# Merging the two products of the high weights into one 512-column matmul in the FFNs of a float32 network

## The edit

XTh and XTl become the two halves of one tile, so that for each k both lie side by side in 512 columns. In gate and up of the FFNs one matmul with the high weights goes over these 512 columns and fills a whole bank of PSUM; the matmul with the low weights adds into the first 256 columns of it. VectorE then adds the two halves with a reduction from PSUM to SBUF: gate before the silu, which now works in SBUF, and up before the product. Gate and up take two banks each instead of one. The other stages keep their three matmuls.

```diff
--- before.py
+++ after.py
@@ -227,8 +227,8 @@
 
         xs_ = sb("x_sb", [P, NT, DM])
         xn = sb("xn", [P, NT, DM])
-        XTh = sb("XTh", [P, KD, SEQ], FP32R)
-        XTl = sb("XTl", [P, KD, SEQ], FP32R)
+        XT = sb("XT", [P, KD, 2, SEQ], FP32R)
+        XTh, XTl = XT[:, :, 0, :], XT[:, :, 1, :]
         ident = sb("ident", [P, P])
         causal = sb("causal", [P, TRI])
         ident_r = sb("ident_r", [P, P], FP32R)
@@ -272,7 +272,7 @@
         var = sb("var", [P, NT])
         rstd = sb("rstd", [P, NT])
 
-        F_NAMES = "silu_done a_done ah_done al_done"
+        F_NAMES = "gate_summed silu_done up_summed a_done ah_done al_done"
         N_NAMES = "sq_done var_done rstd_done n_done t_done h_done l_done"
 
         F, S_N = sems("ffn", F_NAMES), sems("norm", N_NAMES)
@@ -374,6 +374,32 @@
             m.then_inc(block_used, 1)
             return m
 
+        def mul_pair(pe, o, hi, lo, k):
+
+            pe.matmul(o, hi, XT[:, k, :, :].rearrange("p a n -> p (a n)"), start=(k == 0), stop=False)
+            return pe.matmul(o[:, 0:SEQ], lo, XTh[:, k, :], start=False, stop=(k == KD - 1))
+
+        def mul_pairs(pe, n, banks, it=0):
+
+            s = n % SLOTS
+            wait_block(pe, n, it)
+            for c in range(2):
+                for k in range(KD):
+                    sl = slice(k * 2 * P + c * P, k * 2 * P + (c + 1) * P)
+                    m = mul_pair(pe, banks[:, c, :], whi[s][:, sl], wlo[s][:, sl], k)
+            m.then_inc(block_used, 1)
+
+        def mul_first_pairs(pe, n, norm, banks):
+
+            s = n % SLOTS
+            wait_block(pe, n)
+            for k in range(KD):
+                pe.wait_ge(*normed(norm, k))
+                for c in range(2):
+                    sl = slice(k * 2 * P + c * P, k * 2 * P + (c + 1) * P)
+                    m = mul_pair(pe, banks[:, c, :], whi[s][:, sl], wlo[s][:, sl], k)
+            m.then_inc(block_used, 1)
+
         def mul_first_features(pe, n, norm, banks=psG):
 
             s = n % SLOTS
@@ -418,22 +444,23 @@
         def flat(a):
             return a[:, :, :].rearrange("p c n -> p (c n)")
 
-        GATE, UP = psG[:, 0, :], psG[:, 1, :]
-        GATE0, UP0 = psD[:, 2:4, 0:SEQ], psS
+        GATE, UP = PS[:, 6:8, :], PS[:, 4:6, :]
+        GATE0 = PS[:, 2:4, :]
 
         def ffn_pe(pe, i, norm):
             n0, f0 = N[f"ffn{i}"], NFF * i
-            mul_first_features(pe, n0, norm, psD[:, 2:4, :])
-            mul_features(pe, n0 + 1, UP0)
-
-            mul_features(pe, n0 + 2, GATE)
-            mul_features(pe, n0 + 3, UP)
+            mul_first_pairs(pe, n0, norm, GATE0)
+            mul_pairs(pe, n0 + 1, UP)
+
+            mul_pairs(pe, n0 + 2, GATE)
+            pe.wait_ge(F["a_done"], f0 + 1)
+            mul_pairs(pe, n0 + 3, UP)
             pe.wait_ge(F["al_done"], f0 + 1)
             mul_out(pe, n0 + 4, 0, halves(A_T), True, False)
             with pe.Fori(1, NFF - 1) as j:
                 pe.wait_ge(F["a_done"], f0 + j + 1)
-                mul_features(pe, n0 + 2, GATE, j)
-                mul_features(pe, n0 + 3, UP, j)
+                mul_pairs(pe, n0 + 2, GATE, j)
+                mul_pairs(pe, n0 + 3, UP, j)
                 pe.wait_ge(F["al_done"], f0 + j + 1)
                 mul_out(pe, n0 + 4, j, halves(A_T), False, False)
             pe.wait_ge(F["al_done"], f0 + NFF)
@@ -442,9 +469,9 @@
         def ffn_act(act, i, at):
             n0, f0 = N[f"ffn{i}"], NFF * i
 
-            def silu(gate, out, ready):
-                act.wait_ge(block_used, ready)
-                act.activation(out, gate, ACT.Silu).then_inc(F["silu_done"], 1)
+            def silu(j):
+                act.wait_ge(F["gate_summed"], f0 + j + 1)
+                act.activation(flat(ff_s), flat(ff_s), ACT.Silu).then_inc(F["silu_done"], 1)
 
             def left_hi(j, a, free=None):
                 if free is not None:
@@ -453,18 +480,18 @@
                 act.activation(a, flat(ff_a), ACT.Copy).then_inc(F["ah_done"], 1)
 
             hi_upto(act, at, n0 + 2)
-            silu(GATE0, ff_s[:, :, :], n0 + 1)
+            silu(0)
             split_hi(act, n0 + 3)
             left_hi(0, aTh[:, :])
             for c in range(1, 3):
                 split_hi(act, n0 + 3 + c)
-            silu(GATE, flat(ff_s), n0 + 3)
+            silu(1)
             with act.Fori(1, NFF - 1) as j:
                 split_hi(act, n0 + 3, j)
                 left_hi(j, aTh[:, :], n0 + 2 + 3 * j)
                 for c in range(1, 3):
                     split_hi(act, n0 + 3 + c, j)
-                silu(GATE, flat(ff_s), n0 + 3 + 3 * j)
+                silu(j + 1)
             at.n = n0 + 3 * NFF
             left_hi(NFF - 1, A_LAST[0])
             hi_upto(act, at, at.n + 1)
@@ -472,30 +499,47 @@
         def ffn_dve(dve, i, at):
             n0, f0 = N[f"ffn{i}"], NFF * i
 
-            def gated(j, up, out, silu, ready, free=None):
+            def halves_of(banks):
+                return banks.rearrange("p c (h n) -> p c n h", h=2)
+
+            def gate_sum(j, gate, ready):
+
+                dve.wait_ge(block_used, ready)
+                dve.tensor_reduce(out=ff_s[:, :, :], in_=halves_of(gate), axis=AX.X, op=ALU.add)\
+                   .then_inc(F["gate_summed"], 1)
+
+            def gated(j, ready, free=None):
+
                 if free is not None:
                     dve.wait_ge(F["al_done"], free)
                 dve.wait_ge(block_used, ready)
+                dve.tensor_reduce(out=ff_a[:, :, :], in_=halves_of(UP), axis=AX.X, op=ALU.add)\
+                   .then_inc(F["up_summed"], 1)
                 dve.wait_ge(F["silu_done"], f0 + j + 1)
-                dve.tensor_tensor(out, up, silu, ALU.mult).then_inc(F["a_done"], 1)
+                dve.wait_ge(F["up_summed"], f0 + j + 1)
+                dve.tensor_tensor(flat(ff_a), flat(ff_a), flat(ff_s), ALU.mult).then_inc(F["a_done"], 1)
 
             def left_lo(j, hi, lo):
                 dve.wait_ge(F["ah_done"], f0 + j + 1)
                 dve.tensor_tensor(lo, flat(ff_a), hi.bitcast(FP32), ALU.subtract).then_inc(F["al_done"], 1)
 
+            lo_upto(dve, at, n0 + 1)
+            gate_sum(0, GATE0, n0 + 1)
             lo_upto(dve, at, n0 + 2)
-            gated(0, UP0, flat(ff_a), flat(ff_s), n0 + 2)
+            gated(0, n0 + 2)
             split_lo(dve, n0 + 3)
             left_lo(0, aTh[:, :], aTl[:, :])
-            for c in range(1, 3):
-                split_lo(dve, n0 + 3 + c)
-            gated(1, UP, flat(ff_a), flat(ff_s), n0 + 4, f0 + 1)
+            split_lo(dve, n0 + 4)
+            gate_sum(1, GATE, n0 + 3)
+            split_lo(dve, n0 + 5)
+            gated(1, n0 + 4, f0 + 1)
             with dve.Fori(1, NFF - 1) as j:
                 split_lo(dve, n0 + 3, j)
                 left_lo(j, aTh[:, :], aTl[:, :])
-                for c in range(1, 3):
-                    split_lo(dve, n0 + 3 + c, j)
-                gated(j + 1, UP, flat(ff_a), flat(ff_s), n0 + 4 + 3 * j, f0 + j + 1)
+                split_lo(dve, n0 + 4, j)
+                gate_sum(j + 1, GATE, n0 + 3 + 3 * j)
+                split_lo(dve, n0 + 5, j)
+                gated(j + 1, n0 + 4 + 3 * j, f0 + j + 1)
             at.n = n0 + 3 * NFF
             left_lo(NFF - 1, *A_LAST)
             lo_upto(dve, at, at.n + 1)
```

## What the kernel has to compute

```python
def swiglu(h, w_gate, w_up, w_down):
    return (jax.nn.silu(h @ w_gate) * (h @ w_up)) @ w_down

def first_block(x, ...):
    for i in range(DEPTH):                       # DEPTH = 2
        x = x + 0.5 * swiglu(rms_norm(x, norm_w[i, 0]), ffn_w_gate[i, 0], ffn_w_up[i, 0], ffn_w_down[i, 0])
        h = rms_norm(x, norm_w[i, 1])
        x = x + (mamba2_mixer(h, ...) if i % N_MIXERS == 0 else mla_mixer(h, ...))
        x = x + 0.5 * swiglu(rms_norm(x, norm_w[i, 2]), ffn_w_gate[i, 1], ffn_w_up[i, 1], ffn_w_down[i, 1])
    return x

def second_block(x, ...):
    ...
        a, u = jnp.split(h2 @ w_ffn_in[l], 2, axis=-1)
        f = (jax.nn.silu(a) * u) @ w_ffn_out[l]
        x = x + rmsnorm(f, g[3])
```

## The kernel as it stood

| | |
|---|---|
| device time, median of 3 | 1906.05 us (1903.0 to 1907.88) |
| span of the profiled execution | 1902.7 us |
| TensorE busy (PE) | 1811.7 us, 95% |
| VectorE busy (DVE) | 1032.0 us, 54% |
| ScalarE busy (ACT) | 861.5 us, 45% |
| moved from and to HBM | 156 GB/s over the span |

### Its profile

One profiled execution on the slowest core, in us unless ns is written; L12 is line 12 of the kernel. 1 busy time (PEld: TensorE's weight loads), 2 busy tenths in 40 slices (PEclk: granted clock), 3 DMA queues, 4 the chain that ended last, 5 costly groups with the idle time before them and its releaser, 6 DMA issues.

```text
span 1902.7 us, 28746 instructions
## 1 busy us (share of the span) xinstructions
PE 1811.7 (95%) x11747; PEld 1639.7 (86%) x11747; DVE 1032.0 (54%) x1178; ACT 861.5 (45%) x1049; POOL 80.3 (4%) x130
## 2 busy tenths in 40 slices
PE   8999999989999999998789999999997799989998
PEld 7999899877999899997679999987895697879997
DVE  4444696555544544446754444765447454564444
ACT  5334656644433343345534333654435444444433
POOL 0000001320000000000100000001000000000000
PEclk9999999989999999999799999999999899999999
DMA  7555464224555545545124555463552264445552
GB/s 234 192 177 179 142 192 134 89 89 155 164 189 177 188 150 190 178 164 165 50 83 146 187 176 174 152 199 130 177 181 89 89 199 155 162 134 182 195 178 88
DMA packets 212807, 298.38 MB, mean 157 GB/s; under 512 B 12341, under 2 KB 168570, under 8 KB 212730
## 3 DMA queue, kind: packets, MB, share of 16 engines
q1 hardware_dynamic: 212730, 297.30, 48.2%
HBM read 296.21 MB, written 1.05 MB: 156 GB/s over the span
## 4 chain that ended last, share of the span: by engine, by line
PE 88%; DVE 6%; ACT 4%; issue 1%; POOL 1%; DMA 0%; POOLq 0%; DVEq 0%; ACTq 0%
PE PS L371 14%; PE PS L373 14%; PE PS L372 14%; PE PS L313 12%; PE PS L315 11%; PE PS L314 11%; PE PS L598 1%; ACT whi L300 1%; DVE wlo L305 1%; PE PS L765 1%; PE PS L386 1%; PE PS L387 1%; PE PS L388 1%; DVE x_sb L529 1%; ACT xn L540 0%
## 5 line engine op out<-in xcount | busy, mean ns | idle before, releaser
L305 DVE TENSOR_TENSOR wlo<-raw,whi 128x2048 fp32r<-128x2048 f32 (+1 forms) x284 | 642.8, 2265 | 431.7 <-ACT whi L300 431.1
L300 ACT ACTIVATE whi<-raw 128x2048 fp32r<-128x2048 f32 (+1 forms) x284 | 536.1, 1889 | 430.8 <-PE PS L373 309.1
L371 PE MATMUL PS<-XTh,whi 128*128 128x256 f32 x2288 | 647.7, 283 | 1.2 <-DVE wlo L305 1.2
L373 PE MATMUL PS<-XTh,wlo 128*128 128x256 f32 x2288 | 647.1, 283 | 0.0
L372 PE MATMUL PS<-XTl,whi 128*128 128x256 f32 x2288 | 646.9, 283 | 0.0
L371 PEld LDWEIGHTS PS<-XTh,whi 128*128 128x128 f32 x2288 | 438.6, 192 | 3.7 <-DVE wlo L305 1.6
L372 PEld LDWEIGHTS PS<-XTl,whi 128*128 128x128 f32 x2288 | 438.6, 192 | 2.2
L373 PEld LDWEIGHTS PS<-XTh,wlo 128*128 128x128 f32 x2288 | 438.7, 192 | 0.0
L313 PE MATMUL PS<-whi,aTh 128*128 128x512 f32 x400 | 158.4, 396 | 0.0
L314 PE MATMUL PS<-wlo,aTh 128*128 128x512 f32 x400 | 158.2, 396 | 0.0
L315 PE MATMUL PS<-whi,aTl 128*128 128x512 f32 x400 | 158.2, 395 | 0.0
(11 more groups left out here) (351 smaller groups left out, 1973.2 us busy)
## 6 DMA issues: line engine op xcount, KB each, us to landing
raw<-in_w_in SPq DMA_DIRECT2D x112, 512.0 KB, 4.5
raw<-in_ffn_w_gate SPq DMA_DIRECT2D x88, 512.0 KB, 4.6
raw<-in_ffn_w_up SPq DMA_DIRECT2D x88, 512.0 KB, 4.6
raw<-in_ffn_w_down SPq DMA_DIRECT2D x88, 512.0 KB, 4.3
raw<-in_ssm_w_in SPq DMA_DIRECT2D x48, 512.0 KB, 4.5
raw<-in_w_ffn_in SPq DMA_DIRECT2D x44, 512.0 KB, 4.5
raw<-in_w_ffn_out SPq DMA_DIRECT2D x22, 512.0 KB, 4.2
raw<-in_ssm_w_out SPq DMA_DIRECT2D x16, 512.0 KB, 3.7
```

The lines of the kernel that those rows point to most:

```text
L300: act.activation(whi[s][:, 0:size], raw[s][:, 0:size], ACT.Copy).then_inc(hi_done, 1)
L305: dve.tensor_tensor(wlo[s][:, 0:size], raw[s][:, 0:size], whi[s][:, 0:size].bitcast(FP32), ALU.subtract).then_inc(lo_done, 1)
L371: pe.matmul(o, whi[s][:, sl], XTh[:, k, :], start=(k == 0), stop=False)
L373: m = pe.matmul(o, wlo[s][:, sl], XTh[:, k, :], start=False, stop=(k == KD - 1))
```

## A guess before measuring

The prediction took TensorE, busy 95% of the span, to bound the FFNs. 1,760 merges at 5.9 ns save 10.4 us, half a microsecond is given back for stage edges: 1906 - 10 = 1896 us, range 1886 to 1906.

## Measured

New time over old: 0.988, so faster.

The changed kernel takes 1881.03 us (median of 4 runs, 1880.16 to 1885.82) beside 1906.79 us for the kernel before (median of 4, one run more than in the table above). The ratio is 0.988, with a 95% interval of 0.9865 to 0.9894: 1.2% faster, by 20 to 26 us. The predicted direction was right; 1896 us and the range from 1886 us were not.

A forecast was written before the change was run, and what follows sets the result against it.

The forecast's parts named there:

- TensorE sets the time in the FFNs, and what a matmul costs is the distance between starts: FFN inner step: TensorE always busy; pitches of 119.5 ns (256 columns) and 233.1 ns (512) make 17.07 of 17.10 us.
- VectorE's two sums stay off the path: Gate and up: two sums of about 1.2 us a step fit idle time or the 5.6 us down projection.
- The half microsecond set aside: Edges between stages: half a microsecond of the 10.4 us saving given back.
- A merge saves 2 x 119.5 - 233.1 = 5.9 ns: FFN gate and up: each merge of two 256-column matmuls saves 5.9 ns; 1,760 merges save 10.4 us.
- The strongest way to slower: Gate and up: mixed widths or the wide matmul reading x lose 10 ns a pair, making 1924 us; slower given 0.10.

## Afterwards

### Why the time fell by 26 us where 10 were forecast

The question was what merging two 256-column matmuls over the same high weights into one of 512 columns does to an FFN in which TensorE is never idle. The forecast was 1896 us, with a range from 1886 to 1906; the kernel went from 1906.79 to 1881.03 us. The answer: each of the 1,760 merges removes one matmul with its weight load, and that is worth 12.5 ns, the part of it that the columns do not cover. Gate and up took 11.50 us a step for 32 groups before (359.4 ns each) and take 11.10 us after (346.9 ns each); 1,760 x 12.5 ns = 22.0 us of the 20 to 26 us measured. With the merge undone alone, and the new layout, banks, sums and waits kept, the kernel took 1905.47 us, 1.0003 times the time before (0.9993 to 1.0014). The merge is the whole gain.

Point by point:

- **TensorE sets the time in the FFNs, and what a matmul costs is the distance between starts.** Right. Before, 96 x 119.5 + 24 x 233.1 ns = 17.07 us accounted for a step of 17.10 us. After, a step of 16.70 us is busy throughout at a granted clock of 1.00, which is the level of 2.4 GHz, as the steps before were.
- **VectorE's two sums stay off the path.** Right. They take 1.22 us each and VectorE's busy time rises by 129.6 us. The product after the up sum ends 3.3 us before TensorE asks for it. Nothing is lost at the edges between stages: TensorE's idle time goes from 91.0 to 87.9 us. The half microsecond set aside for them was not needed.
- **A merge saves 2 x 119.5 - 233.1 = 5.9 ns.** This is the step that failed: the saving was mis-sized by half, 12.5 ns being measured. The price of the wide matmul, 233.1 ns, was read from the down projection, a stage that the change does not touch, and it makes a pair 233.1 + 119.5 = 352.6 ns, where 346.9 ns were measured. In gate and up wide matmuls in a row cost 227 ns: with the low weights' matmul widened as well, 64 of them took 14.53 us, 227.0 ns each. Then 2 x 119.5 - 227.0 = 12.0 ns, and 227.0 + 119.5 = 346.5 ns for a pair. Times 1,760, 12.0 ns would have given 21 us. Only the sum of the pair bears this out: its starts stand 231 ns apart from wide to narrow and 116 ns from narrow to wide, so neither of the two prices is seen by itself beside the other.
- **The strongest way to slower: narrow and wide matmuls side by side do not keep their pitches and lose 10 ns on each pair.** The loss did not happen: it would have made a pair longer than the 359.4 ns of the three matmuls before. That the pitches are not kept one by one is true, but their sum came out shorter.

What was missing was a price made of parts. Less their columns at 2.4 GHz (106.7 and 213.3 ns), a 256-column matmul of gate and up costs 119.5 - 106.7 = 12.8 ns more, and a wide one 227.0 - 213.3 = 13.7 ns. The two agree within 1 ns; the down projection's 233.1 - 213.3 = 19.8 ns stands out. That the same price did not fit both shapes was to be seen in the rows before the change, and it should have widened the range on the fast side: with about 13 ns for each matmul the forecast is 1906 - 1,760 x 0.013 = 1883 us. The trace of the kernel before also held the lower price for a wide matmul. In a projection with the transposed x as the stationary operand 95 intervals pass between these two starts, 226.9 ns each:

```profile
1565.56 0.40 PE L313 MATMUL PS<-whi,XTh 128*128 128x512 f32 x1
...
1587.12 0.39 PE L315 MATMUL PS<-whi,XTl 128*128 128x512 f32 x1
```

Other projections of that trace with x as the stationary operand stand at up to 232 ns.

The Trainium skill, in TensorE: Matmul & The Clock Gate, section "Wait — 56ns, not 53.3ns?", gives a fixed cost of about 2.5 ns for each matmul behind another once warm. This kernel's streams, fp32r with a new load for each matmul, show about 13 ns; the measurement decides here.

Why the down projection's wide matmuls cost 6 ns more stays open. With x in place of the down weights as the moving operand they stayed at 233 ns (kernel 1880.65 us). With its loops turned so that both row tiles follow each other they stayed at 233 ns too (1880.04 us). With x in place of the gated product as the stationary operand the second half of them fell to 226.7 ns, but the pairs of gate and up rose from 346.9 to 352.8 ns and the kernel to 1890.39 us. So it is neither the moving operand nor the order of tiles; it depends on the stationary side, or on something that shifts with it, and it can move to another part of the step.

### What to carry to other kernels

In a stream of matmuls that keeps TensorE busy, count matmuls as well as columns: two moving operands that share a stationary one and lie side by side can go in one matmul, and here each such merge gave 12.5 ns, 3.5% of the three-matmul group, against VectorE work that found its place in idle time. Price a new shape as its columns at the granted clock plus the fixed part read from the same stage, and check that the fixed part agrees between shapes; where it does not, as between gate/up and down here, give both as bounds of the range. Do not cut a matmul so small that its columns no longer cover a weight load: here the cut of one of 256 columns into two of 128 cost 112 ns, nine times what a merge gives.

### What the runs showed of the hardware

- A short matmul with its own weight load costs more than its columns. Cutting a 256-column matmul into two of 128 added 112 ns for each of 1,760 cuts (1881.03 to 2078.68 us), though the columns stayed the same. The two halves themselves started 0.06 us apart; the time went ahead of the first of them (0.29 us behind a wide matmul's start, against 0.23 us without the cut) and ahead of the next wide one (0.11 us), while weight loads started no closer together than about 0.11 us. The Trainium skill, in TensorE: Matmul & The Clock Gate, section "LDWEIGHTS (loading the stationary operand)", puts a load at its columns over 1.2 GHz. For 128 columns that makes 106.7 ns, an estimate, and the trace's 0.11 us agrees with it.
- From 256 columns up, added columns cost their number at 2.4 GHz: widening 1,760 matmuls from 256 to 512 columns cost 106.6 ns each (1881.03 to 2068.56 us), and 256 columns at 2.4 GHz are 106.7 ns.
- The fixed part is not one number for a kernel: 13 to 14 ns in gate and up, 20 ns in the down projection. A change of the down projection's stationary operand alone made the untouched pairs of gate and up 6 ns longer (346.9 to 352.8 ns), nearly all of it between the start of the wide matmul and that of the narrow one.
